# Four of the first block's modulation groups multiplied on TensorE in column groups

### Which function is being tuned?

```python
def first_block(x, c, ..., w_ada, b_ada, w_in, ...):
    cond = silu(c)                                   # 1 x 1024
    mod = cond @ w_ada + b_ada                       # 1024 x 6144, in f32
    shift1, scale1, gate1, shift2, scale2, gate2 = split(mod, 6)
    hmix = _rmsnorm(x, norm_mix_w) * (1.0 + scale1) + shift1
    proj = hmix @ w_in                               # 512 tokens
    ...                                              # conv, attention, gated delta rule
    x = x + gate1 * mixed
    hffn = _rmsnorm(x, norm_ffn_w) * (1.0 + scale2) + shift2
    x = x + gate2 * _hier_moe(hffn, ...)
```

### Which lines change?

`ada8` to `ada11` no longer use `ada_sum` and `sum_pe`. TensorE multiplies each in four column groups of 32 columns (`quarter_pe`), ScalarE copies the bank into the slot's first slice (`quarter_act`), and TensorE sums the four partial rows with four matmuls of one column (`quarter_turn_pe`). The products of `ada8`, `ada9` and `ada10` stand ahead of the fourth tile of `xq_in`, `cc_in` and `z_in`, and their turns behind it; the product of `ada11` follows `z_in`, and its turn stands between the first two score pairs of attention. `ada_rest_pe` and `ada_rest_act` are gone.

```diff
+        def quarter_pe(pe, g):
+            weights_here(pe, g)
+            bank_free(pe, g.first_tile)
+            for a in range(KD // 4):
+                for i, rows_ in enumerate(QUARTERS):
+                    k = 4 * a + i
+                    mm = pe.matmul(bank[g.first_tile % 4][rows_, :], small[:, 4 + k:5 + k].broadcast_to([P, 32]),
+                                   ring_tile(g)[:, k, :], start=(a == 0), stop=(a == KD // 4 - 1))
+            mm.then_inc(sem("mod_used"), 1)
+        def quarter_act(act, g, n):
+            act.wait_ge(sem("mod_used"), 4 + n)
+            act.activation(ring_tile(g)[:, 0, :], bank[g.first_tile % 4][:], ACT.Copy).then_inc(sem("mod_kept"), 1)
+        def quarter_turn_pe(pe, g, n):
+            pe.wait_ge(sem("mod_kept"), 4 + n)
+            for m in range(4):
+                mm = pe.matmul(bank[g.first_tile % 4][:, m:m + 1], ring_tile(g)[:, 0, m * P:(m + 1) * P], sum_rows,
+                               start=True, stop=True)
+            mm.then_inc(sem("tile_ready"), 1)
 in_pe:
-            in_project(pe, xq_slices)
-            sum_pe(pe, L["ada8"][0])
-            in_project(pe, cc_slices)
-            sum_pe(pe, L["ada9"][0])
-            in_project(pe, z_slices)
+            for n, (slices, g) in enumerate(((xq_slices, L["ada8"][0]), (cc_slices, L["ada9"][0]),
+                                             (z_slices, L["ada10"][0]))):
+                in_project(pe, slices[:3])
+                quarter_pe(pe, g)
+                in_project(pe, slices[3:])
+                if n == 2:
+                    quarter_pe(pe, L["ada11"][0])
+                quarter_turn_pe(pe, g, n + 1)
 in_act:
+                if i == 3:
+                    quarter_act(act, L["ada8"][0], 1)
...
+            quarter_act(act, L["ada11"][0], 4)
+            ada_act(act, L["ada10"][0])
+            ada_act(act, L["ada11"][0])
 in_dve:
-            for i, g in enumerate((L["ada8"][0], L["ada9"][0])):
+            for i in range(2):
                 for m in range(4):
-                    ada_sum(dve, g, cond, step, range(2 * m, 2 * m + 2))
...
-            ada_sum(dve, L["ada10"][0], cond, step)
 na_pe:
             scores(0)
-            pe.wait_ge(sem("tile_read"), L["z_in"][0].first_tile + 4)
+            quarter_turn_pe(pe, L["ada11"][0], 4)
+            pe.wait_ge(sem("tile_read"), L["ada11"][0].first_tile + 1)
             scores(1)
 block1_pe, block1_act, block1_dve:
-            ada_rest_pe(pe)
-            ada_rest_act(act)
-            ada_sum(dve, L["ada11"][0], small[:, 4:12], ordered(dve, "ada_dve"))
```

More of the change, by code:

```diff
@@ L56 @@
 N_EARLY_SQUARES = 4
+N_QUARTERED = 4
 SQUARES = ("ident", "ones", "mean", "gdn_id", "inc_f", "inc_b", "str_f", "str_b", "gdn_f", "gdn_b", "gdn_far", "before", "hg_causal",
@@ L162, in summed @@
         layer(name, mat, [(0, KD, 512 * i, 512)], [0 if apart else 1])
-        layers[name][0].sum_index = ada
+        layers[name][0].sum_index = ada if ada < 4 else ada - N_QUARTERED
         layers[name][0].apart = apart
@@ L1068, in in_act @@
             for i, (dst, tile) in enumerate(zip((4, 5, 6, 7, 0, 1, 2, 3), tiles_of(*L["xq_in"], *L["cc_in"]))):
+                if i == 3:
+                    quarter_act(act, L["ada8"][0], 1)
                 if i == 4:
                     ada_act(act, L["ada8"][0])
+                if i == 7:
+                    quarter_act(act, L["ada9"][0], 2)
                 if i < 2 or i >= 4:
@@ L1078, in in_act @@
                     split(CC_AT + 6 + j)
+                if j == 3:
+                    quarter_act(act, L["ada10"][0], 3)
                 b = read_tile(act, tile)
                 act.activation(W(24 + j), b[:], ACT.Silu).then_inc(sem("tile_read"), 1)
+            quarter_act(act, L["ada11"][0], 4)
+            ada_act(act, L["ada10"][0])
+            ada_act(act, L["ada11"][0])
         def conv3(dve, step, dst, src, taps):
```

### What did one profiled run look like?

How to read it: one execution, slowest core, us unless ns; L and a number is a source line. 1 busy time by engine, 2 the same in 40 slices (tenths; PEclk the granted TensorE clock), 3 DMA queues, 4 the chain that set the end, 5 groups by cost and what they waited for, 6 DMA issues and landing times.

```text
span 3056.0 us, 37576 instructions
## 1 busy us (share of the span) xinstructions
PE 2844.4 (93%) x15372; PEld 2048.3 (67%) x15372; DVE 1659.9 (54%) x2713; ACT 1024.4 (34%) x1640; POOL 18.7 (1%) x36
## 2 busy tenths in 40 slices
PE   7997888998888899999999999999999978899998
PEld 5875755334434488786567788886867755678887
DVE  5675765332222553439436355556899968453444
ACT  4336233110100332534424222235222265543343
POOL 0000000000000000000000000000000000000000
PEclk9998989999999999999999999999999989999999
DMA  8531004899999622220321345520222210222220
GB/s 310 180 111 56 3 3 176 361 427 428 427 428 428 255 85 81 83 83 29 111 81 51 138 172 208 192 76 28 92 81 83 103 35 28 89 105 97 96 83 28
DMA packets 138326, 453.03 MB, mean 148 GB/s; under 512 B 7233, under 2 KB 10945, under 8 KB 125761
## 3 DMA queue, kind: packets, MB, share of 16 engines
q1 hardware_dynamic: 129968, 434.38, 37.5%
q10 hardware_dynamic: 5904, 8.14, 0.8%
q0 software_dynamic: 2304, 8.39, 0.7%
HBM read 446.70 MB, written 4.19 MB: 148 GB/s over the span
## 4 chain that ended last, share of the span: by engine, by line
PE 69%; DVE 16%; DMA 10%; ACT 3%; issue 2%; SPq 0%; DVEq 0%; ACTq 0%
PE bank L476 15%; PE bank L478 15%; PE bank L477 15%; DMA A<-in_expert_w 9%; PE bank L2170 5%; DVE A L3557 4%; PE bank L2813 3%; DVE ring_parts L472 2%; PE bank L608 1%; PE bank L1546 1%; PE bank L2190 1%; DMA ring<-in_w_in 1%; DVE ring L817 1%; DVE small L3797 0%; PE bank L373 0%
## 5 line engine op out<-in xcount | busy, mean ns | idle before, releaser
L478 PE MATMUL bank<-A_parts,ring_parts 128*128 128x512 f32 (+1 forms) x992 | 388.8, 392 | 0.0
L472 DVE TENSOR_TENSOR ring_parts<-ring,A_parts 128x1024 fp32r<-128x1024 f32 x200 | 243.8, 1223 | 244.3 <-ACT A_parts L465 244.1
L465 ACT ACTIVATE A_parts<-ring 128x1024 fp32r<-128x1024 f32 x200 | 209.6, 1053 | 434.2 <-PE bank L478 416.9
L476 PE MATMUL bank<-A_parts 128*128 128x512 f32 x728 | 287.5, 395 | 3.4 <-DVE ring_parts L472 3.2
L477 PE MATMUL bank<-A_parts 128*128 128x512 f32 (+1 forms) x720 | 278.8, 387 | 0.0
L476 PE MATMUL bank<-h_parts,A_parts 128*128 128x512 f32 (+1 forms) x688 | 270.0, 392 | 2.4 <-DVE h_parts L2606 2.3
L477 PE MATMUL bank<-h_parts,A_parts 128*128 128x512 f32 x664 | 259.5, 391 | 0.0
L478 PE MATMUL bank<-h_parts,ring_parts 128*128 128x512 f32 x648 | 253.2, 391 | 0.0
L2170 PE MATMUL bank<-ring,A 128*64 128x512 f32 (+1 forms) x960 | 219.0, 594 | 34.1 <-DMA ring<-in_expert_w 21.0
L478 PEld LDWEIGHTS bank<-A_parts,ring_parts 128*128 128x128 f32 (+1 forms) x992 | 187.3, 189 | 40.4
L477 PE MATMUL bank<-ring_parts 128*128 128x512 f32 x512 | 201.2, 393 | 0.0
(11 more groups left out here) (692 smaller groups left out, 5220.7 us busy)
## 6 DMA issues: line engine op xcount, KB each, us to landing
ring<-in_expert_w SPq DMA_DIRECT2D x62, 2048.0 KB, 17.4
ring<-in_w_in SPq DMA_DIRECT2D x37, 2048.0 KB, 8.5
A<-in_expert_w SPq DMA_DIRECT2D x33, 2048.0 KB, 21.3
ring<-in_w_ada SPq DMA_DIRECT2D x24, 2048.0 KB, 12.4
ring<-in_w_ff SPq DMA_DIRECT2D x16, 2048.0 KB, 8.2
ring<-in_w_ffn_gate SPq DMA_DIRECT2D x5, 2048.0 KB, 7.9
ring<-in_w_ffn_up SPq DMA_DIRECT2D x5, 2048.0 KB, 7.8
ring<-in_w_o SPq DMA_DIRECT2D x4, 2048.0 KB, 7.9
```

The costliest lines, as they stand in the source:

```text
L465: act.activation(parts(s.shaped(high(s.q % 2))), s.raw(), ACT.Copy).then_inc(sem("split_high"), 1)
L472: eng.tensor_tensor(parts(s.raw()), s.raw(), parts(s.shaped(high(s.q % 2))), ALU.subtract)\
L476: pe.matmul(out, parts(w_high), parts(r_low), start=start, stop=False)
L478: return pe.matmul(out, parts(w_low), parts(r_high), start=False, stop=stop)
```

### How fast was the old version?

| what | value |
| --- | --- |
| median of 3 runs | 3056.69 us (3056.42 to 3056.79) |
| the profiled execution's own time | 3057.86 us |
| its span in the trace | 3056.0 us |
| TensorE (PE) busy | 2844.4 us, 93% |
| VectorE (DVE) busy | 1659.9 us, 54% |
| ScalarE (ACT) busy | 1024.4 us, 34% |
| mean granted TensorE clock | 0.974 of full speed |

### What did the forecast say?

TensorE was taken to set the pace over the projections, VectorE in attention. The terms 7.1 + 0.9 + 0.4 - 1.2 = 7.2 us slower gave 3063.9 us, with a range from 3060.5 to 3067.0 us.

### What happened to the run time?

Run time stayed within half a per cent, up by 0.25%.

The changed kernel is slower: 3066.49 us median of 8 runs against 3057.26 us for the kernel before, ratio 1.0025 with a 95% interval of 1.0015 to 1.0034. The ratio amounts to about 7.6 us, its interval to 4.6 to 10.4 us; the two medians lie 9.2 us apart. The profiled execution shows a span of 3064.5 us against 3056.0 us.

What follows compares the result with a forecast made beforehand.

Steps and rivals of the forecast that it cites:

- VectorE's sums were hidden work: Projections to attention: the four sums of about 6 us each that VectorE loses are almost all hidden work.
- The products' size: On TensorE ahead of attention: four products cost 7.1 us, plus some 0.1 us each for going in and out.
- ada10's turn on the path, ada11's hidden: ada10's turn, 0.9 us, moves ahead of attention; ada11's turn between two score pairs hides behind about 2.5 us of VectorE work.
- The wait that goes: In the projections: TensorE's 1.0 us wait ahead of ada8's sum goes, with about 0.2 us of gap around it.
- Attention, paced by VectorE, ends as much later as it starts: Attention, paced by VectorE once it has begun, starts and ends later by the whole sum, 7.2 us.
- The way to the other side: Products overlap with the drain of neighbouring tiles, cost half; attention loses TensorE gaps; near 3059 us, within 0.2% (chance 0.27).

### Why was the prediction right, and where its terms were off?

The main cause of the outcome: four products in column groups, with ada10's turn, were put on TensorE in program order ahead of attention, where TensorE sets the pace, and they replaced sums on VectorE that ran beside it and were waited for during 1.0 us only. The stretch from xq's first matmul to the first score instruction grew by 7.87 us, from 69.96 to 77.83 us. With ada8 and ada9 alone on TensorE it grew by 2.91 us, with ada10 and ada11 alone by 5.07 us, and with each product issued twice by 14.66 us.

- **VectorE's sums were hidden work: right.** The prediction had all but about 1.2 us of the four sums' 24 us off the path. With those sums cut to two of eight slices (18.4 us less work on VectorE), and nothing added on TensorE, the stretch ahead of attention was 1.30 us shorter and the time didn't measurably change (ratio 0.9994, interval 0.9985 to 1.0004). In the changed kernel VectorE waits 11.18 us ahead of attention and 17.29 us behind it, where it waited 0.18 and 11.38 us.
- **The products' size: low by 8%.** The forecast was 1.79 us for each product, and 0.1 us for going in and out of it, an estimate for which it gave no working. The second pass of a doubled product cost 1.70 us. A single product took 1.86 us from its first matmul to the next tile's, and the neighbouring matmuls stood 0.08 us further apart ahead of it and 0.10 us behind it than the 0.23 us inside a tile. So a product costs 2.04 us, four of them 8.2 us against 7.5 us forecast: the product itself was put a little high, and the under-sized term is what is paid once per product, 0.34 us instead of 0.1 us. The Trainium skill, on the page "TensorEngine Tiling (Array Packing)", section "Key Properties", says that a change of the tiling mode drains the engine. These 0.34 us are in line with that, but no run separates the change of mode from other causes, and the 0.10 us behind a product also stand behind the one-column sums, which use no column groups (0.32 us from the first to the second matmul of the tile at 169.21 us of the kernel before).
- **ada10's turn on the path, ada11's hidden: right.** ada10's turn took 0.99 us until the first scores, forecast was 0.9 us. ada11's turn delays the second score pair, with 0.26 us of waiting for ScalarE, but VectorE works on the first pair until then and runs on without a gap.
- **The wait that goes: right.** 1.2 us was forecast, 1.30 us is what cutting the sums gained. The ledger is then 4 x 2.04 + 0.99 - 1.30 = 7.85 us, and the trace has 7.87 us.
- **Attention, paced by VectorE, ends as much later as it starts: not quite.** In the trace it started 7.68 us later than before (xq itself started 0.19 us earlier), and the stage behind it 7.20 us later. From the first score instruction to the keys' products attention took 46.35 us before and 45.87 us after, at a granted clock of 0.93 and 0.96 of full speed. All of these 0.48 us lie in VectorE's wait for one score pair, 0.64 us before and 0.16 us after, so TensorE set the pace there. The gain is no fixed part of the change: with ada10 and ada11 alone on TensorE, and with each product doubled, the same instructions of attention took 46.91 us.
- **The way to the other side: didn't happen.** By it the products would have overlapped with the tiles around them, and attention would have lost its gaps of TensorE at the lower clock. The products overlapped with nothing: each has its 1.85 us on the chain of waits. Attention gave back 0.48 us.

So it is partly luck that 7.2 us forecast and 7.6 us measured lie so close: a product that was put too low stands against half a microsecond that attention gave back in the profiled execution. The totals alone, with an interval of 4.6 to 10.4 us, couldn't show either.

### What carries over to other kernels?

A sum on an engine that runs beside the bottleneck costs only the wait that it causes, here 1.3 us for 24 us of work; moved onto the bottleneck, even a product that takes about a third of the sum's time per group (2.0 us against about 6 us) is paid in full. Before work is moved off an engine, its waits should be read: what the bottleneck waits for it is the bound of the gain. When a total scatters by more than the effect, the distance between two fixed instructions in the trace gives the effect, and doses (half, whole, twice) show whether it is the cause.

### What did the runs show of the hardware?

Attention took 45.87 us in the changed kernel and 46.35 us in the kernel before. It took 46.34 us with ada8 and ada9 alone on TensorE, 46.91 us with ada10 and ada11 alone, and also 46.91 us with each product doubled. It took 48.51 us with VectorE's sums of ada8 to ada11 cut to two of eight slices and nothing added on TensorE. Each is one profiled execution. What differs is how much of TensorE's work falls onto the lower of its two clock levels.

Early in attention TensorE idles, while VectorE and ScalarE work on the first scores: 3.56 us with the sums cut, and 3.57 us in the kernel before. Its timeline behind that, with the sums cut:

```profile
219.04 1.97 PE L1197 MATMUL bank<-square,A 128*128 128x128 f32 x8 [3.56 <-DVE A L1231]
220.93 2.08 PE L1187 MATMUL bank<-A 64*128 64x512 f32 x4
222.94 1.97 PE L1197 MATMUL bank<-square,A 128*128 128x128 f32 x8
...
227.12 1.09 PE L1197 MATMUL bank<-square,A 128*128 128x128 f32 x8
```

Eight transposes take 1.97 us, twice, and then 1.09 us. In the kernel before they take 1.97, 1.45 and 1.09 us. Busy time and granted clock by stretch with the sums cut (us, busy of PE, PEld, DVE, ACT and POOL, PEclk, DMA share, GB/s):

```profile
213.00:219.00 6.00, 1.86 (x8) 0.30 (x4) 5.89 (x10) 3.25 (x8) 0.00 (x0) 0.95 0.00 0
219.00:225.00 6.00, 5.96 (x22) 3.80 (x24) 5.26 (x9) 3.09 (x9) 0.00 (x0) 0.50 0.01 3
225.00:231.00 6.00, 5.47 (x50) 3.38 (x51) 5.25 (x11) 5.21 (x13) 0.00 (x0) 0.98 0.00 0
213.00:261.50 48.50, 38.40 (x251) 22.04 (x248) 28.48 (x50) 34.60 (x76) 0.00 (x0) 0.89 0.00 1
```

In the kernel before, in the stretches that answer to the first two:

```profile
215.20:221.20 6.00, 1.85 (x8) 0.30 (x4) 5.90 (x10) 3.24 (x8) 0.00 (x0) 0.82 0.00 0
221.20:227.20 6.00, 5.97 (x32) 3.97 (x34) 5.25 (x9) 3.60 (x10) 0.00 (x0) 0.61 0.01 3
```

The changed kernel, whose ada11 turn cuts the idle time to 2.96 us, in the stretches that answer to these:

```profile
222.90:228.90 6.00, 2.79 (x16) 1.40 (x15) 5.90 (x10) 3.98 (x9) 0.00 (x0) 1.00 0.68 221
228.90:234.90 6.00, 5.83 (x38) 3.60 (x40) 5.86 (x11) 4.20 (x10) 0.00 (x0) 0.72 1.05 394
...
222.90:268.70 45.80, 35.12 (x244) 19.61 (x243) 27.24 (x48) 35.39 (x77) 0.00 (x0) 0.96 0.26 92
```

A stretch at 0.50 of full speed is the level of 1.2 GHz. In the kernel before, part of the time at that level fell into the idle gap (0.82); with the sums cut nearly all of it fell onto work (0.95, then 0.50). Up to VectorE's last scaling of the probabilities that makes 28.89 us against 28.18 us. The larger part of the 2.16 us that attention lost with the sums cut comes later. Behind 2.32 us of waiting for ScalarE, as long in both kernels, TensorE went on at 0.66 with the sums cut and at 1.00 in the kernel before (the first line is the one with the sums cut):

```profile
249.10:254.10 5.00, 4.53 (x6) 1.50 (x6) 0.00 (x0) 2.96 (x7) 0.00 (x0) 0.66 0.00 0
```

```profile
250.60:255.60 5.00, 4.32 (x9) 1.39 (x10) 0.00 (x0) 4.18 (x8) 0.00 (x0) 1.00 0.00 0
```

From the last scaling to the keys' products it took 19.62 us against 18.17 us. The two parts, 0.71 and 1.45 us, are more than the 1.3 us that cutting the sums had gained. The Trainium skill, on the page "TensorE: Matmul & The Clock Gate", section "Part 1: The HAM clock gate", says that the clock is set by how busy the array has been recently; the trace agrees in so far as the clock fell around idle gaps (0.50 behind 3.56 us of idling). Why the gap of 2.32 us was followed by the lower level in one kernel and not in the other, these runs don't show.

The same scatter appears in stages that no edit touches. From the start of the scan to the end of the output projection the kernel before took 99.1 us at a granted clock of 0.90, the kernel with ada10 and ada11 alone on TensorE 95.7 us at 0.93, in the profiled executions (the first line is the kernel before):

```profile
371.60:470.70 99.10, 84.26 (x731) 58.17 (x732) 56.86 (x139) 35.34 (x76) 0.00 (x0) 0.90 0.02 2
```

```profile
375.90:471.60 95.70, 81.17 (x731) 55.71 (x732) 56.48 (x140) 35.15 (x76) 0.00 (x0) 0.93 0.02 3
```

Whether that follows from the shift of the stages or differs from one execution to the next of the same kernel wasn't tried; the 28 runs of the kernel before, spread over 11 us, speak for at least some of the latter.
